# Another distribution of the modulation rows over the phases of a two-block transformer kernel

**Profile.** The page is one execution under the profiler, slowest core; times in us unless marked ns, Lnnn a source line. Parts: engine busy times, 40 slices in busy tenths (PEclk is TensorE's granted clock), DMA queues, the critical chain, the costliest instruction groups (busy, mean ns, idle before and its releaser), DMA issues.

```text
span 2307.8 us, 27795 instructions
## 1 busy us (share of the span) xinstructions
PE 2211.8 (96%) x11192; PEld 1862.0 (81%) x11192; DVE 1686.6 (73%) x1991; ACT 1058.6 (46%) x1346; POOL 74.4 (3%) x109
## 2 busy tenths in 40 slices
PE   4499999999999999999999999999999999999998
PEld 2388888888778878888888788888888888888887
DVE  6867877778777767757778786667888886774444
ACT  4143345554346654543455533455444443443333
POOL 0000000000000000000011100000000000000000
PEclk8599999999999999999999999999999999999999
DMA  9887788888986756768877888655666665657553
GB/s 381 337 284 273 263 301 301 316 311 313 316 281 208 253 173 224 244 229 311 278 266 270 285 311 265 243 203 200 227 239 234 224 227 168 205 182 251 188 200 128
DMA packets 244916, 583.43 MB, mean 253 GB/s; under 512 B 11994, under 2 KB 14830, under 8 KB 239412
## 3 DMA queue, kind: packets, MB, share of 16 engines
q1 hardware_dynamic: 232560, 535.93, 67.4%
q0 software_dynamic: 11088, 43.30, 5.5%
q10 hardware_dynamic: 1140, 2.43, 0.3%
HBM read 562.71 MB, written 18.90 MB: 252 GB/s over the span
## 4 chain that ended last, share of the span: by engine, by line
PE 82%; DVE 9%; DMA 5%; ACT 2%; issue 1%; ACTq 0%; DVEq 0%
PE gemm L1843 24%; PE gemm L1802 13%; PE gemm L1803 13%; PE gemm L1804 13%; PE gemm L1844 12%; DVE w_lo L1127 3%; DMA mod_stage<-in_w_mod 3%; DMA w_stage<-in_w_ada 2%; PE gemm L1847 2%; DVE mod_acc L1121 1%; PE extra L1621 1%; DVE mod_acc_scale L1105 1%; PE gemm L1846 1%; ACT w_hi L794 1%; PE extra L1752 1%
## 5 line engine op out<-in xcount | busy, mean ns | idle before, releaser
L1127 DVE TENSOR_TENSOR w_lo<-w_stage,w_hi 128x1024 fp32r<-128x1024 f32 x730 | 860.6, 1222 | 426.6 <-ACT w_hi L794 426.2
L794 ACT ACTIVATE w_hi<-w_stage 128x1024 fp32r<-128x1024 f32 x730 | 731.1, 1051 | 827.2 <-PE gemm L1804 411.8
L1843 PE MATMUL gemm<-operand_main,w_hi 128*128 128x512 f32 x2535 | 914.0, 402 | 12.8 <-DVE proj L1525 8.9
L1844 PE MATMUL gemm<-operand_main,w_lo 128*128 128x256 f32 x2535 | 715.3, 282 | 0.0
L1843 PEld LDWEIGHTS gemm<-operand_main,w_hi 128*128 128x128 f32 x2535 | 481.5, 190 | 126.4 <-DVE w_lo L1127 10.5
L1844 PEld LDWEIGHTS gemm<-operand_main,w_lo 128*128 128x128 f32 x2535 | 483.7, 191 | 7.6
L1802 PE MATMUL gemm<-w_hi,operand_main 128*128 128x512 f32 x960 | 380.2, 396 | 5.3 <-DVE w_lo L1127 1.9
L1804 PE MATMUL gemm<-w_hi,operand_main 128*128 128x512 f32 x960 | 375.3, 391 | 0.0
L1803 PE MATMUL gemm<-w_lo,operand_main 128*128 128x512 f32 x960 | 375.2, 391 | 0.0
L1121 DVE SCALAR_TENSOR_TENSOR mod_acc<-mod_stage,c_silu,mod_acc 128x1024 f32<-128x1024 f32 x180 | 228.7, 1297 | 53.0 <-DMA mod_stage<-in_w_mod 47.3
L1802 PEld LDWEIGHTS gemm<-w_hi,operand_main 128*128 128x128 f32 x960 | 181.2, 189 | 44.9 <-issue 5.5
(11 more groups left out here) (233 smaller groups left out, 1735.4 us busy)
## 6 DMA issues: line engine op xcount, KB each, us to landing
w_stage<-in_w_in SPq DMA_DIRECT2D x129, 1024.0 KB, 5.7
mod_stage<-in_w_mod SPq DMA_DIRECT2D x192, 512.0 KB, 6.1
w_stage<-in_w_up SPq DMA_DIRECT2D x88, 1024.0 KB, 5.0
w_stage<-in_w_down SPq DMA_DIRECT2D x44, 1024.0 KB, 5.0
w_stage<-in_w_merge SPq DMA_DIRECT2D x32, 1024.0 KB, 6.2
w_stage<-in_w_out SPq DMA_DIRECT2D x32, 1024.0 KB, 7.6
w_stage<-in_w_ada SPq DMA_DIRECT2D x31, 1024.0 KB, 7.6
mod_stage<-in_w_ada SPq DMA_DIRECT2D x32, 512.0 KB, 5.6
```

What stands on the lines that cost most here:

```text
L794: return nc.scalar.activation(o, i_, f, **kw)
L1127: tt(WL[:, slot_of(n), c0:c1], WST[:, slot_of(n), c0:c1], WH[:, n % HIS, c0:c1].bitcast(F32), ALU.subtract)\
L1843: mm(G[:, m, :], hi, x_of(k), start=(k == 0), stop=False)
L1844: ins = mm(G[:, m, T:2 * T], lo, x_of(k)[:, 0:T], start=False, stop=False)
```

**Timings so far.**

- median of 3 runs: 2309.62 us
- lowest, highest: 2307.46, 2317.7 us
- profiled execution, its own time: 2309.62 us
- its span: 2307.8 us
- TensorE (PE) busy: 2211.8 us, 96%
- VectorE (DVE) busy: 1686.6 us, 73%
- ScalarE (ACT) busy: 1058.6 us, 46%
- mean granted TensorE clock: 0.973
- mean DMA rate: 253 GB/s

**Reference program.**

```python
# block 1
mod = jax.nn.silu(c) @ w_ada + b_ada                  # (1, 3 * 2048)
shift, scale, gate = jnp.split(mod, 3, axis=-1)
h = rmsnorm(x, pre_g) * (1.0 + scale[:, None]) + shift[:, None]
...                                                   # projections, attention, pooling, merge
o = merged @ w_out
x = x + gate[:, None] * rmsnorm(o, post_g)
# block 2
mod = c_act @ w_mod + b_mod                           # (1, 6 * 2048)
sh1, sc1, g1, sh2, sc2, g2 = jnp.split(mod, 6, axis=-1)
h = _rms_norm(x, mix_norm_pre) * (1.0 + sc1[:, None]) + sh1[:, None]
y = _token_mixer(h, ...)                              # attention, gated linear attention (GLA), merge, w_out
x = x + g1[:, None] * _rms_norm(y, mix_norm_post)
h = _rms_norm(x, ffn_norm_pre) * (1.0 + sc2[:, None]) + sh2[:, None]
y = _conv_ffn(h, ...)
x = x + g2[:, None] * _rms_norm(y, ffn_norm_post)
```

**Patch.** Rows of four parts are laid out over the phases in another way, some vectors are finished at another place, and two hooks move.

- Part 2: three rows in each of the phases in 1 to 3 and in_gates 0 and 1, one in gate_p1, none in u1 (before: 2, 2, 2, 2, 2, 3, 3 from u1 on).
- Part 4: branch1 2, 2, 2, 2 and out1 3, 3, 2, 0 rows (before: 2, 3, 3, 2 and 0, 3, 3, 0). The angle work of RoPE stands in other slots.
- Part 7: gates2 takes 3 and 3 rows (before 4 and 4), branch2 3, 3, 4 (before 2, 3, 3). Its sum over the partitions (mod_end) is moved from the stage between out2 and the FFN to the end of the third branch2 phase, and the affine columns of the FFN norm are made in out2's last phase.
- The eight scans of the gate's cumulative sum stand together in the first qkvb phase, slot 6 (before: four each in slots 2 and 6 of the second).
- Two waits of TensorE on finished vectors change with it.

```diff
-        phases.append(Phase("u1", 0, [one(3072)], mod=(2, 0, 2), slots=(1, 2)))
+        phases.append(Phase("u1", 0, [one(3072)]))
         for n, c in enumerate((512, 1024, 1536)):
-            phases.append(Phase("in", n + 1, [one(c)], mod=(2, 2 + 2 * n, 2), slots=(0, 2), hooks=pool(n)))
+            phases.append(Phase("in", n + 1, [one(c)], mod=(2, 3 * n, 3), slots=(0, 2, 1), hooks=pool(n)))
         for i in range(2):
-            phases.append(Phase("in_gates", i, [one(2048 + 1536 * i)], mod=((2, 8, 2), (2, 10, 3))[i], slots=(0, 2) if i == 0 else (0, 1, 2),
+            phases.append(Phase("in_gates", i, [one(2048 + 1536 * i)], mod=((2, 9, 3), (2, 12, 3))[i],
                                 hooks={} if i else pool(3), post=[]))
-        phases.append(Phase("gate_p1", 0, [one(4096)], mod=(2, 13, 3), slots=(0, 1, 2), post=[("mod_end", 2), ("silu1", 0), ("v1", 0)]))
+        phases.append(Phase("gate_p1", 0, [one(4096)], mod=(2, 15, 1), slots=(1,), post=[("mod_end", 2), ("silu1", 0), ("v1", 0)]))
...
-                                hooks=behind, mod=(4, (0, 2, 5, 8)[i], (2, 3, 3, 2)[i]), slots=(0, 1, 2) if i in (1, 2) else (0, 2)))
+                                hooks=behind, mod=(4, 2 * i, 2), slots=(0, 2)))
         for i in range(4):
-            behind = ({0: [("merged_turn", (0, 2))], 1: [("merged_turn", (0, 3)), ("merged_split", (0, 2))],
-                       2: [("merged_split", (0, 3))]}, {0: [("rope_angle", 0)], 1: [("rope_angle", 1)]}, {0: [("rope_sin", 0)]}, {2: [("root_table", 0)]})[i]
+            behind = ({0: [("merged_turn", (0, 2))], 1: [("merged_turn", (0, 3)), ("merged_split", (0, 2)), ("rope_angle", 0)],
+                       2: [("merged_split", (0, 3)), ("rope_angle", 1)]}, {0: [("rope_sin", 0)]}, {}, {2: [("root_table", 0)]})[i]
             phases.append(Phase("out1", i, [Group(A["w_out"][0], 512 * i, 4, "merged", "row", tiles=4, r=i, k=0)],
-                                hooks=behind, mod=(4, (10, 10, 13, 16)[i], (0, 3, 3, 0)[i]), post=[("resid", 0)] if i == 3 else []))
+                                hooks=behind, mod=(4, 8 + 3 * i, (3, 3, 2, 0)[i]), post=[("resid", 0)] if i == 3 else []))
...
-            if i == 1:
-                behind[2] = behind[2] + [("gk_cum", 1)]
-                behind[6] = behind[6] + [("gk_cum", 2)]
+                behind[6] = behind[6] + [("gk_cum", 1)]
...
-                                mod=((6, 9, 3), (6, 12, 4), (7, 0, 4), (7, 4, 4))[i], slots=(4, 5, 6, 2),
+                                mod=((6, 9, 3), (6, 12, 4), (7, 0, 3), (7, 3, 3))[i], slots=(4, 5, 6, 2),
...
-                                mod=((7, 8, 2), (7, 10, 3), (7, 13, 3), None)[i], slots=(4, 2, 3) if i else (2, 4),
-                                post=[]))
+                                mod=((7, 6, 3), (7, 9, 3), (7, 12, 4), None)[i], slots=(4, 2, 3, 0) if i else (2, 3, 4),
+                                post=[("mod_end", 7)] if i == 2 else []))
...
-                      {}, {}, {2: [("root_table", 1)]})[i]
+                      {}, {}, {2: [("next_gain", 2), ("root_table", 1)]})[i]
...
-                    if k < 2:
-                        stage_mod_end((4, 7)[k])
-                        affine_of(k + 1)
+                    if k == 0:
+                        stage_mod_end(4)
+                        affine_of(1)
...
+                if name == "next_gain":
+                    affine_of(2)
...
-                if name == "gk_cum" and arg:
+                if name == "gk_cum" and arg == 1:
                     dve.wait_ge(start["gk_in"], 32)
-                    for t in range(4 * arg - 4, 4 * arg):
+                    for t in range(8):
...
-                    if p == 2:
-                        pe.wait_ge(modv_ready, (5, 8)[k])
+                    if p == 2 and k == 0:
+                        pe.wait_ge(modv_ready, 5)
...
-                if what == "resid" and k < 2:
-                    mod_end((4, 7)[k])
+                if what == "resid" and k == 0:
+                    mod_end(4)
...
-                            pe.wait_ge(modv_ready, (4, 7)[blk])
+                            pe.wait_ge(modv_ready, 4 * blk + 4)
```

**Estimate beforehand.** TensorE was taken to bound the kernel nearly everywhere the change acts. The terms 2.7 - 2.1 - 1.9 + 2 + 1 gave +1.7 us, that is 2311 us, range 2303 to 2319 us, no change by the 0.5% bound.

**Outcome.** The kernel now needs 0.56% more time.

| | before | after |
|---|---|---|
| median of 14 runs | 2309.73 us | 2322.21 us |
| lowest, highest | 2306.62, 2317.7 us | 2319.51, 2330.09 us |
| profiled execution, its own time | 2309.62 us | 2331.55 us |
| its span | 2307.8 us | 2329.7 us |

The ratio is 1.0056, with a 95% interval of 1.0045 to 1.0066: slower by about 13 us. The profiled execution of after lies 9 us above its own median, so its gaps say where time goes, but sum to more than the usual loss.

The account below looks back on a forecast made before the run.

Parts of the forecast that it names:

- In the first phases three rows instead of two should fit.: Part 2's rows in the first phases: a third row per phase should fit; no cost was entered in the sum.
- The summing, put at +2.7 us.: Accumulator 7's summing, moved behind the third branch2 phase: costs its full 3.9 us there, net +2.7 us.
- the gain at the old place: Between the last w_out_2 group and the transposes: transposes start about 0.9 us sooner, plus 0.3 us for two VectorE steps.
- The gain of 2.1 us in the gates2 phases.: One of two 2.1 us waits for masked GLA scores, in a gates2 phase losing its slot-2 row, goes: -2.1 us.
- The gap of 1.9 us at 625 us closed, and as much lost in out1's first phase.: Gap at 620 to 630 closes with branch1 at two rows, -1.9 us; out1's first phase with three rows loses +2 us.
- The scans, +1 us.: Eight scans of 0.67 us each, back to back in VectorE's stream, mostly covered by two slabs of lead: +1 us.

**Why the prediction was wrong.**

The main cause: in the phases that make the first block's projections, three modulation rows instead of two made VectorE's stream, work and waits together, longer than TensorE's, and TensorE then waited for VectorE to evict the PSUM banks. This new layout of part 2's rows alone, on the kernel before, took 1.0036 times as long (1.0024 to 1.0048), about 8.3 of the 13 us lost. The second cause is the summing of part 7, moved from a place where most of it was hidden to one where TensorE had no gap: alone 1.0025 times as long (1.0012 to 1.0038), about 5.8 us. The rows of part 7 alone (0.9992, 0.9977 to 1.0006) and those of part 4 alone (1.0008, 0.9996 to 1.0021) are not clear of nothing, and nearly cancel. The four ratios add up to +0.61%, the change as a whole is at +0.56%; each of the four is uncertain by 0.12% or more, so that they meet so closely is in part luck.

**"In the first phases three rows instead of two should fit."** This step failed; it gave 0 us to what costs 8.3. It was the only term for which the prediction named no rows. They were there to be read. A phase of four slabs takes TensorE 24.2 us (the pooling matmuls of the kernel before start at 188.44 and 212.63 us). VectorE is busy for 19.4, 20.0 and 20.7 us of it in the three phases from 205 us on, and a row is 2.4 us more, start to start (two halves of 1.28 us whose records overlap). What is left is the room for waits. Three rows in neighbouring slots bring such waits: a half can be fetched only when the same half of the row before is used, and its landing takes 5.6 us (median, the new layout of part 2 alone). The three phases, from the traces of the kernel with short loads (first two columns) and of that with the new layout of part 2 alone (last two), in us:

| phase from | VectorE busy, three rows | room in 24.2 | VectorE's waits for landings | TensorE idle behind it |
|---|---|---|---|---|
| 205 | 21.7 | 2.5 | 2.5 | 1.2 |
| 229 | 22.3 | 1.9 | 1.9 | 0.4 |
| 254 | 23.0 | 1.2 | 2.9 | 2.5 |

TensorE is idle longest where the waits exceed the room. With part 2's second and third rows loaded short (landing 1.8 us) the loss was gone, ratio 1.0000 (0.9988 to 1.0012), though VectorE did all its work and was busy for 87.18 of 100 us. With the same rows loaded whole but 7/8 of their arithmetic left out the ratio was 1.0002 (0.9989 to 1.0014), though VectorE waited 20.4 us for landings in those 100 us. So neither the work nor the landing is the cause by itself: their sum against 24.2 us is. The Trainium skill ("DMA: Bandwidth & Descriptors", Anatomy of one DMA) puts a fixed part of about 2.0 us into each DMA, for the path of GpSimd's queue. The loads here are SyncE's, and their short form, 64 KB, landed in 1.8 us (median), near that figure and below it.

Not separated is the number of rows from their spacing, which changed together: no run has three rows with a slot between them. The kernel before has one phase with three rows in neighbouring slots, behind the last pooling, from 278 us on. VectorE waited there too (1.75 and 0.34 us), but it had no pooling work, and TensorE was never idle.

**The summing, put at +2.7 us.** The idea was right and the size was off: the 3.9 us of the summing would be paid in full at the new place, and the old place would give little back, 1.2 us. It measured +5.8 us (2.8 to 8.8). The term that was missing is the clock. Behind the moved summing, TensorE's granted clock was 0.78 and 0.88 in two stretches of 10 us where the kernel before has 1.00, so a part of them ran at 1.2 instead of 2.4 GHz, and the lag grew by another 3.0 us. In the trace of the change as a whole it was 1.7 us. The profile shows TensorE as busy all through, with the 32 instructions of one column each. The Trainium skill ("TensorE: Matmul & The Clock Gate", What's actually happening) says that the clock is set by how busy TensorE has been recently. In this case it fell although the busy time was 10.00 of 10.00 us before, in and behind the summing, so the busy time of a profile does not foretell it. The trace of the kernel before does: in the 10 us behind the same summing at its old place the clock was 0.69. The other part is the gain at the old place: put at 1.2 us, it was 0.5 us (the lag fell by 3.9 and rose by 3.4 us), as TensorE waited 4.7 us there for the normed rows and the clock dipped there in both kernels.

**The gain of 2.1 us in the gates2 phases.** The wait went as foreseen: of the two waits for the masked GLA scores, 2.1 us each, one was left. Part 7's rows alone measured -1.8 us, with an interval that holds zero too, and they brought a new gap of 0.8 us in the first branch2 phase, which the prediction did not have.

**The gap of 1.9 us at 625 us closed, and as much lost in out1's first phase.** The sum was near by luck (0 against +1.8 us, not clear of zero), the parts were not. With part 4's rows alone moved, the gap at 625 us only shrank from 1.9 to 1.4 us. The row that lands late ahead of it is in a phase that had two rows before as well, and it stayed late: VectorE waited 5.7 us for it before and 5.0 us then. The new gap in out1's first phase was 6.0 us, not 2, and most of that was given back in the phases behind it, which became lighter.

**The scans, +1 us.** No run was made for them. In the two traces TensorE waits once beside them, 1.5 us before and 1.6 us after; nothing shows a cost.

So the prediction of no change failed for one term that was set to zero and one that was half its size, not for a term that went the other way.

**What to carry to other kernels.**

Before work is added to an engine that feeds the bottleneck, add up its busy time over one phase and hold the sum against the bottleneck's time for that phase. What is left is the room for all its waits together: here 1.2 to 2.5 us with the third row, and waits of 1.9 to 2.9 us turned into gaps. Add up busy time and not the durations of the records, which overlap at their ends; the durations alone would make 23.8 us of what was 23.0. With a stage of two halves, each load is issued only after the row before is used, so rows in neighbouring slots wait for their landing. A step that hides behind another engine's chain costs little where it is (0.5 us here), and its full length, with the clock behind it, where the bottleneck is full.

**What the runs showed of the hardware.**

A run of one-column matmuls can be followed by a lower granted clock though TensorE shows as busy. Behind the moved summing it was 0.78 and 0.88 in stretches of 10 us, against 1.00 and 1.00 at the same place without it. It is the rule in this program: the eight traces hold seven such summings each (without the first two, where the clock was at 0.5 before them already), and in the 10 us from its last matmul on the mean granted clock was 0.68 to 0.85 behind 51 of the 56 and 1.00 behind five, while just before each it was 1.00. One of the five is that of part 6 in the profiled execution of before. From 1208 to 1218 us the clock was 1.00 there and 0.83 in the kernel with part 7's summing moved, which is the same up to there. The two rows:

```profile
1208.00:1218.00 10.00, 10.00 (x62) 8.85 (x61) 6.08 (x6) 7.87 (x8) 2.97 (x2) 1.00 0.57 185
```

```profile
1208.00:1218.00 10.00, 10.00 (x53) 8.75 (x53) 6.54 (x8) 7.62 (x8) 2.96 (x2) 0.83 0.51 164
```

62 matmuls of before against 53 of the other were started in the same 10 us. Such a difference belongs to the scatter of single executions, and a sum of lags from one pair of profiles should be held against the median of several runs: here 22 us in the profiled pair, of which 4.8 us lie around this summing, and 13 us by the ratio.
